# Sublayer boundaries worked tile by tile, with rows made once by GpSimd, roots by GpSimd, and transposes in four banks

## What was changed

The three loads of gains and ada biases into `rows` are replaced: while the second layer's overflow experts run, GpSimd writes the ada rows to device memory, loads them back with biases and gains spread over 96 partitions, combines them, and stores three finished rows for each of the six sublayers. In the second block GpSimd loads these rows, broadcast over 128 partitions, one sublayer ahead. At a boundary each tile of 128 tokens passes through squares (ScalarE), root (GpSimd, by `pow` with -0.5), and product and sum (VectorE) by itself. Of the first two weight pieces, ScalarE now rounds one in `after_*`, and VectorE splits the second only after the turning. The transposes write four banks, one for half a tile, without a wait between them. All other reciprocal roots except the one for the 32 head groups go to GpSimd too, and the output is stored tile by tile.

```diff
+        def root_pool(pool, n):
+            pool.wait_ge(mean_ready, roots[0] + 1)
+            nc.gpsimd.tensor_tensor(rs[:, 2, 0:n], rs[:, 0, 0:n], half[:, 0:n], ALU.pow).then_inc(root_ready, 1)
+            roots[0] += 1
+        def root_arrived(dve, t):
+            dve.wait_ge(root_ready, t.root.at(1))
+            t.add(root=1)
...
+        mod_all = masks_all[0:96, 384:384 + 8 * 64].rearrange("p (r n) -> p r n", n=64)
+        mod_sum, mod_bias, mod_pre, mod_post = mod_all[:, 0:3], mod_all[:, 3:6], mod_all[:, 6], mod_all[:, 7]
+        def mod_part(src, l, s):
+            return src[l, 3 * s * D:3 * (s + 1) * D].rearrange("(r c n) -> c r n", r=3, n=64)
+        def mod_pool(pool, o, c):
+            l, s = c // 3, c % 3
+            here = slice(16 * c, 16 * (c + 1))
+            if o == 1:
+                if c == 0:
+                    pool.wait_ge(ada_added, 1 + 5 * L)
+                if c < 4:
+                    r = ada_row(c, 0)
+                    to = mod_raw.rearrange("l (r d) -> r l d", d=D)
+                    for m in range(2):
+                        pool.dma_start(to[c + 4 * m], rows[r + m:r + m + 1, :, :]).then_inc(mod_out, 16)
+                else:
+                    h = c - 4
+                    r = ada_row(1 + h, 2)
+                    pool.dma_start(mod_raw[:, 8 * D + 512 * h:8 * D + 512 * (h + 1)],
+                                   rows[r:r + 1, :, 512 * h:512 * (h + 1)]).then_inc(mod_out, 16)
+            elif o == 2:
+                pool.dma_start(mod_bias[here], mod_part(A["ada_b_2"], l, s)).then_inc(mod_in, 16)
+            elif o == 3:
+                if c == 0:
+                    pool.wait_ge(mod_out, 16 * 10)
+                pool.dma_start(mod_sum[here], mod_part(mod_raw, l, s)).then_inc(mod_in, 16)
+            elif o == 4 and c < 2:
+                gain = A[("norm_pre_2", "norm_post_2")[c]].rearrange("l s (c n) -> (l s c) n", n=64)
+                pool.dma_start((mod_pre, mod_post)[c], gain).then_inc(mod_in, 16)
+            elif o == 4 and c == 5:
+                pool.wait_ge(mod_in, 16 * 14)
+                nc.gpsimd.tensor_tensor(mod_sum, mod_sum, mod_bias, ALU.add)
+                nc.gpsimd.tensor_scalar(mod_post, mod_post, part_weight[:, 0:1], None, ALU.mult)
+                pool.drain()
+                nc.gpsimd.tensor_scalar(mod_sum[:, 1], mod_sum[:, 1], 1.0, None, ALU.add)
+                nc.gpsimd.tensor_tensor(mod_sum[:, 2], mod_sum[:, 2], mod_post, ALU.mult)
+                pool.drain()
+                nc.gpsimd.tensor_tensor(mod_sum[:, 1], mod_sum[:, 1], mod_pre, ALU.mult)
+                pool.drain()
+            elif o == 5:
+                pool.dma_start(mod_rows[c].rearrange("r (c n) -> c r n", n=64), mod_sum[here]).then_inc(mod_stored, 16)
...
         def over_pool(pool, l):
...
+            root_pool(pool, 4)
+            root_pool(pool, NT)
             pool.wait_ge(xh_ready, l + 1)
...
+                    if l == L - 1:
+                        mod_pool(pool, o, c)
...
+            root_pool(pool, NT)
...
-        scale1 = temp[:, 0:D]
         flat = proj_all[:, :]
-        post = flat[:, 2 * N_IN - D:2 * N_IN]
-        def squares_scalar(act, t, buf):
-            act.wait_ge(dve_did, t.dve_step.at())
+        scale1, shift = (flat[:, 2 * N_IN - i * D:2 * N_IN - (i - 1) * D] for i in (2, 1))
+        post = kv_all[:, 0:D]
+        carried = temp[:, 0:NT * D].rearrange("p (t d) -> p t d", t=NT)
+        def squares_scalar(act, buf, tt, at):
+            nc.scalar.activation(temp[:, 2 * D:3 * D], buf[:, tt, :], ACT.Square, accum_out=small[:, 7, at:at + 1])
+            act.drain().then_inc(squared, 1)
+        def norm_pool(pool, k, at):
+            pool.wait_ge(squared, k + 1)
+            nc.gpsimd.tensor_scalar(rs[:, 0, at:at + 1], small[:, 7, at:at + 1], 1.0 / D, 1e-6, ALU.mult, ALU.add)
+            pool.drain()
+            nc.gpsimd.tensor_tensor(rs[:, 2, at:at + 1], rs[:, 0, at:at + 1], half[:, 0:1],
+                                    ALU.pow).then_inc(norm_ready, 1)
+        def scale_pool(pool, n):
+            if n > 0:
+                pool.wait_ge(y_new, 2 * n)
+            for dst, r in ((scale1, 1), (shift, 0)):
+                pool.dma_start(dst, mod_rows[n, r].partition_broadcast(P)).then_inc(scale_loaded, 16)
+        def post_pool(pool, n):
+            if n > 0:
+                pool.wait_ge(x_new, 2 * n)
+            pool.dma_start(post, mod_rows[n, 2].partition_broadcast(P)).then_inc(post_loaded, 16)
+        def sublayers_pool(pool):
+            pool.wait_ge(mod_stored, 16 * 6)
+            scale_pool(pool, 0)
+            post_pool(pool, 0)
+            for n, (l, s) in enumerate(SECOND):
+                for tt in range(NT):
+                    norm_pool(pool, 4 * n + tt, 2 + tt)
+                if n + 1 < len(SECOND):
+                    scale_pool(pool, n + 1)
+                if s == 1:
+                    root_pool(pool, 8)
+                for tt in range(NT):
+                    norm_pool(pool, 4 * n + 2 + tt, tt)
+                if n + 1 < len(SECOND):
+                    post_pool(pool, n + 1)
+        def before_tensor(pe, t, n):
+            projected(pe, t)
+            for g in range(4):
+                tt, b0 = g // 2, 4 * (g % 2)
+                pe.wait_ge(y_new, 2 * n + tt + 1)
+                for i in range(4):
+                    last = nc.tensor.transpose(ps[:, 4 + g, i * P:(i + 1) * P],
+                                               Y[:, tt, (b0 + i) * P:(b0 + i + 1) * P], ident[:, :])
+                last.then_inc(turned, 1)
+                t.add(turn=1)
+            pe.wait_ge(turned_lo, t.turn.at(2))
+        def before_scalar(act, t, n):
             for tt in range(NT):
-                nc.scalar.activation(temp[:, (1 + tt) * D:(2 + tt) * D], buf[:, tt, :], ACT.Square,
-                                     accum_out=small[:, 7, tt:tt + 1])
-            act.drain().then_inc(act_did, 1)
-            t.add(act_step=1, dve_step=1)
-            rsqrt_scalar(act, t, NT)
-        def root_vector(dve, t, n, width, add=1e-6):
-            t.add(act_step=1)
-            dve.wait_ge(act_did, t.act_step.at())
-            nc.vector.tensor_scalar(rs[:, 0, 0:n], small[:, 7, 0:n], 1.0 / width, add, ALU.mult,
-                                    ALU.add).then_inc(dve_did, 1)
-            t.add(dve_step=1, act_step=1)
-            dve.wait_ge(act_did, t.act_step.at())
-        BANKS = lambda k: ps[:, 2 * k:2 * k + 2, :].rearrange("p b n -> p (b n)")
-        SCALE, GAIN, GATE, POST_GAIN, SHIFT = (BANKS(k) for k in (0, 1, 3, 2, 0))
-        carried = wide[:, 0:NT * D].rearrange("p (t d) -> p t d", t=NT)
-        def before_tensor(pe, t, l, s):
-            projected(pe, t)
-            pe.wait_ge(row_used, t.row.at(1))
-            for k, r in ((0, ADAB + 3 * s + 1), (1, PRE + s), (3, ADAB + 3 * s + 2), (2, POST + s), (0, ADAB + 3 * s)):
-                if k == 3:
-                    pe.wait_ge(y_used, t.y.at(0, 2) + 2)
-                if r == ADAB + 3 * s:
-                    pe.wait_ge(row_used, t.row.at(-1))
-                for h in range(2):
-                    u = r - ADAB if r < ADAB + 8 else 8 + h
-                    which = ident[:, r:r + 1] if r < ADAB else pick2[:, u:u + 1]
-                    last = nc.tensor.matmul(ps[:, 2 * k + h, :], which.to_broadcast([P, P]),
-                                            rows[:, l, h * 512:(h + 1) * 512], start=True, stop=True)
-                last.then_inc(row_ready, 1)
-                t.add(row=1)
-            t.add(act_step=2, dve_step=2)
-            x_transpose_tensor(pe, t, Y)
-        def before_scalar(act, t, first):
-            squares_scalar(act, t, X)
-            first(act, t, split_scalar)
-            t.add(dve_step=1, row=5)
-            turn_scalar(act, t, x_groups(Y)[1])
-        def scale_vector(dve, t):
-            dve.wait_ge(row_ready, t.row.at(1))
-            nc.vector.tensor_copy(scale1, SCALE).then_inc(row_used, 1)
-            dve.drain()
-            dve.wait_ge(row_ready, t.row.at(2))
-            nc.vector.scalar_tensor_tensor(scale1, scale1, 1.0, GAIN, ALU.add, ALU.mult).then_inc(row_used, 1)
-            t.add(row=2)
-            dve.drain()
-        def before_vector(dve, t, weight, clear, first):
+                if n == 0:
+                    act.wait_ge(dve_did, t.dve_step.at())
+                else:
+                    act.wait_ge(x_new, 2 * (n - 1) + tt + 1)
+                squares_scalar(act, X, tt, 2 + tt)
+            if n == 0:
+                split_scalar(act, t)
+            split_scalar(act, t)
+            for g in range(4):
+                tt, b0 = g // 2, 4 * (g % 2)
+                act.wait_ge(turned, t.turn.at(1))
+                nc.scalar.copy(XTh[:, b0:b0 + 4, tt * P:(tt + 1) * P],
+                               ps[:, 4 + g, :].rearrange("p (b s) -> p b s", s=P)).then_inc(turned_hi, 1)
+                t.add(turn=1)
+        def before_vector(dve, t, n, clear):
```

(154 more changed lines are left out.)

40 lines of the change are left out of this document (15 added, 25 removed).

## The program it belongs to

```python
def sublayer(x, fn, g_pre, g_post, shift, scale, gate, weight):
    hmod = rms_norm(x, g_pre) * (1 + scale[:, None, :]) + shift[:, None, :]
    y = rms_norm(fn(hmod), g_post)
    return x + weight * gate[:, None, :] * y

def second_block(x, c, ada_w, ada_b, ...):
    c_act = jax.nn.silu(c)
    for i in range(DEPTH):
        mod = (c_act @ ada_w[i] + ada_b[i]).reshape(B, N_SUB, 3, D_MODEL)
        ...
        weights = (FFN_HALF, 1.0, FFN_HALF)
        for s in range(N_SUB):
            x = sublayer(x, fns[s], norm_pre[i, s], norm_post[i, s],
                         mod[:, s, 0], mod[:, s, 1], mod[:, s, 2], weights[s])
    return x
```

## Baseline

| | before |
|---|---|
| median of 3 runs (lowest to highest) | 2860.41 us (2859.42 to 2861.47) |
| the profiled execution's own time | 2854.96 us |
| its span | 2853.2 us |
| TensorE matmul busy | 2368.1 us, 83% |
| VectorE busy | 1214.0 us, 43% |
| ScalarE busy | 840.6 us, 29% |
| GpSimd busy | 136.9 us, 5% |
| mean granted TensorE clock | 0.88 of full speed |
| chain that ended last, by engine | PE 73%, DVE 12%, DMA 4%, ACT 4%, DVEq 4% |

### One profiled run, no edit

The page is one execution under the profiler, slowest core; times in us unless marked ns, Lnnn a source line. Parts: engine busy times, 40 slices in busy tenths (PEclk is TensorE's granted clock), DMA queues, the critical chain, the costliest instruction groups (busy, mean ns, idle before and its releaser), DMA issues.

```text
span 2853.2 us, 30033 instructions
## 1 busy us (share of the span) xinstructions
PE 2368.1 (83%) x11306; PEld 1625.9 (57%) x11306; DVE 1214.0 (43%) x1664; ACT 840.6 (29%) x1039; POOL 136.9 (5%) x144
## 2 busy tenths in 40 slices
PE   6877689995968779995999765799799786868997
PEld 5643444434835343442787654588588576646786
DVE  3445430004445440003455533555555556554555
ACT  3324210002324210001333322433433333233333
POOL 4000011110000011110000000000000000000000
PEclk9978899997978789998999866899899898558999
DMA  8557349994565539995454420355355243002453
GB/s 195 182 203 260 143 197 417 413 377 147 161 242 200 211 143 419 417 417 196 155 183 147 132 75 30 103 179 178 103 185 173 97 147 106 30 0 89 162 189 105
DMA packets 216512, 535.51 MB, mean 188 GB/s; under 512 B 24226, under 2 KB 63954, under 8 KB 190912
## 3 DMA queue, kind: packets, MB, share of 16 engines
q1 hardware_dynamic: 193584, 507.74, 49.7%
q0 software_dynamic: 14880, 12.90, 1.9%
q10 hardware_dynamic: 7920, 13.18, 1.3%
HBM read 602.42 MB, written 13.11 MB: 216 GB/s over the span
## 4 chain that ended last, share of the span: by engine, by line
PE 73%; DVE 12%; DMA 4%; ACT 4%; DVEq 4%; issue 3%; ACTq 0%; POOL 0%; SPq 0%; POOLq 0%
PE ps L449 14%; PE ps L450 14%; PE ps L451 14%; PE ps L1121 8%; PE ps L1144 4%; PE ps L1157 3%; DVE w_lo L427 2%; PE ps L885 2%; DMA ring<-in_ada_w 2%; PE ps L1179 2%; ACT w_hi L420 1%; PE ps L2448 1%; PE ps L1106 1%; PE ps L1543 1%; DVE temp L2528 1%
## 5 line engine op out<-in xcount | busy, mean ns | idle before, releaser
L427 DVE TENSOR_TENSOR w_lo<-ring,w_hi 128x2048 fp32r<-128x2048 f32 (+4 forms) x232 | 502.1, 2169 | 599.5 <-ACT w_hi L420 598.7
L420 ACT CAST w_hi<-ring 128x2048 fp32r<-128x2048 f32 (+4 forms) x232 | 418.2, 1807 | 666.1 <-PE ps L451 660.5
L449 PE MATMUL ps<-w_hi,XTh 128*128 128x512 f32 (+5 forms) x1248 | 481.7, 386 | 20.3 <-DVE XTl L641 11.8
L450 PE MATMUL ps<-w_lo,XTh 128*128 128x512 f32 (+5 forms) x1248 | 477.5, 383 | 0.0
L451 PE MATMUL ps<-w_hi,XTl 128*128 128x512 f32 (+5 forms) x1248 | 477.1, 382 | 0.0
L449 PEld LDWEIGHTS ps<-w_hi,XTh 128*128 128x128 f32 x1248 | 242.2, 194 | 69.4 <-DVE XTl L641 10.8
L451 PEld LDWEIGHTS ps<-w_hi,XTl 128*128 128x128 f32 x1248 | 241.9, 194 | 45.3
L450 PEld LDWEIGHTS ps<-w_lo,XTh 128*128 128x128 f32 x1248 | 242.6, 194 | 43.1
L885 PE MATMUL ps<-ring,mid 128*32 128x512 f32 x576 | 102.7, 748 | 61.8 <-DMA ring<-in_ada_w 39.0
L449 PE MATMUL ps<-w_hi,hTh 128*128 128x512 f32 x352 | 140.5, 399 | 11.2 <-DVE hTl L830 10.4
L450 PE MATMUL ps<-w_lo,hTh 128*128 128x512 f32 x352 | 139.3, 396 | 0.0
(11 more groups left out here) (444 smaller groups left out, 3328.7 us busy)
## 6 DMA issues: line engine op xcount, KB each, us to landing
moe_w<-in_w SPq DMA_DIRECT2D x144, 1024.0 KB, 10.2
ring<-in_ffn_w SPq DMA_DIRECT2D x128, 1024.0 KB, 5.1
ring<-in_ada_w SPq DMA_DIRECT2D x72, 1024.0 KB, 5.9
proj<-in_w SPq DMA_DIRECT2D x48, 1024.0 KB
ring<-in_w_in SPq DMA_DIRECT2D x32, 948.0 KB, 5.1
ring<-in_mb_w_in SPq DMA_DIRECT2D x20, 1024.0 KB, 5.2
ring<-in_ml_w_in SPq DMA_DIRECT2D x12, 1024.0 KB, 5.2
ring<-in_w_out SPq DMA_DIRECT2D x8, 1024.0 KB, 6.3
```

Of the source, the lines that this page charges most:

```text
L420: nc.scalar.copy(w_hi[:, i, 0:n], ring[:, j, 0:n]).then_inc(hi_ready, 1)
L427: nc.vector.tensor_tensor(w_lo[:, i, 0:n], ring[:, j, 0:n], w_hi[:, i, 0:n].bitcast(F32), ALU.subtract).then_inc(raw_used, 1)
L449: nc.tensor.matmul(out, sh, mh, start=start, stop=False)
L450: nc.tensor.matmul(out, sh, ml, start=False, stop=False)
```

## Forecast, written ahead of the run

The prediction took a chain of small steps, mostly on VectorE, to bound the kernel where the change acts. Gains of 50, 10, 3 and 4 us less 5 us sum to 62 us; it forecast 2800 us, range 2784 to 2824 us.

## On the chip

Change in run time: -1.8%.

| | before | after |
|---|---|---|
| median (lowest to highest) | 2859.91 us (2852.24 to 2861.47, 4 runs) | 2807.33 us (2802.88 to 2812.79, 4 runs) |
| profiled execution's own time | 2854.96 us | 2802.88 us |
| its span | 2853.2 us | 2801.1 us |
| TensorE matmul busy | 2368.1 us | 2316.6 us |
| VectorE busy | 1214.0 us | 1182.1 us |

The ratio is 0.9824, with a 95% interval of 0.9802 to 0.9846: 52.6 us less by the medians, 52.1 us less between the two profiled spans. The sum predicted was 62 us, the time predicted 2800 us.

The account below looks back on a forecast made before the run.

Parts of the forecast that it names:

- the row work: At each boundary, the VectorE operations that make the broadcast rows; claimed to leave the path, 4.9 us.
- the second round trip of the turning: At each boundary, the round trip of about 4 us behind the weight splits, in two banks; claimed to leave the path.
- VectorE's own work at the boundary behind the Mamba mixer: What stays on VectorE: 9.9 us of products and sums, one split of 2.25 us, four turns of 0.7 us; 14.9 us.
- 10 us for each of the five inner boundaries: From last eviction to next first product: about 17.5 us instead of 27.8, some 10 us each, 50 us in all.
- 2.5 us for waits on GpSimd: Added to VectorE's 14.9 us at a boundary; issuing the next gain row's load ahead of a root estimated at 1 us.
- The first boundary: The boundary entered from the layer norm; claimed to give about as much as each other boundary, 10 us.
- The end: The kernel's end, where both tiles wait for two table loads and each other; claimed to give 3 us.
- The roots in the two layers' latent projections and in the two mixers: Roots in the latent projections and the two mixers; claimed to give 1 us each, 4 us.
- The transfers between the expert gathers: Some thirty small GpSimd transfers between the second layer's expert gathers; 5 us taken off the gain.
- The feared outcome: Transfers and waits for them hold up expert gathers by over 60 us, kernel about 2870 us; slower given 0.03.

## Review

### Why the prediction held, and which of its terms did not

The main cause of the 52.6 us is that the chain of small steps between two sublayers, in which TensorE has no product to do, got shorter. The five inner boundaries went from 27.9 to 20.0 us each, 39.3 us in all, and the first one from 24.6 to 15.6 us. The largest single piece is the turning of the input, that is its transposition by TensorE and the splitting of the result into a high and a low part: with both weight splits ahead of it and two banks in place of four put back alone, the kernel took 2829.3 us, 22.0 us more.

- The prediction said that VectorE carries this chain and that the row work, one weight split, ScalarE's table loads and the second round trip of the turning leave it. The traces bear this out. VectorE's own work at the boundary behind the Mamba mixer is 14.8 us (20.2 us less 5.4 us of waits for roots); 14.9 us were predicted.
- It counted 10 us for each of the five inner boundaries, 50 us; 39.3 us were measured. This is the term that failed, and in it the step "2.5 us for waits on GpSimd", with 1 us in it for issuing the next gain row's load ahead of a root. VectorE waits 5.4 us for roots at the boundary that was read. The issue itself takes 0.6 us. But between the two operations of a root stands a drain of GpSimd, and it lasts until the load just issued has landed: the power starts 0.2 us behind the landing at all five inner boundaries, after 2.7 to 3.4 us of idle time. With the load issued behind the two roots the kernel took 2788.7 us, 18.6 us less, and the five boundaries took 16.2 us less; with the load left in its place and the root made by the power alone, without the first operation and the drain, it took 2784.2 us.
- For the same reason the row work's removal was worth less than its 4.9 us. When that much work was put back on VectorE, a boundary grew by 1.3 us, since the work filled the wait for the root that the drain held up; with the next load behind the roots, so that no root was held up, it grew by 4.6 us.
- Roots on GpSimd take longer than its operations do alone. The power takes 0.54 us where VectorE is idle and 1.34 us where a VectorE operation with two SBUF operands is under way; in the case read it ended 0.4 us behind that operation. The Trainium skill, "SBUF — State Buffer", section "SBUF: two separate sides", states that VectorE and GpSimd share a port pair under an exclusive lock that an operation holds to its end; the trace agrees, as the 0.54 and 1.34 us show. No run took VectorE's operation away by itself. VectorE then waits some 0.4 us for each second root.
- The first boundary was put at 10 us and gave 9.1; VectorE waits 3.7 us there for the scale row, whose load GpSimd issues only after the last root of the layer norm, and another 1.9 us for its first root.
- The end was put at 3 us and gave 3.4.
- The roots in the two layers' latent projections and in the two mixers were put at 1 us each, 4 us. In the latent projections VectorE's wait fell from 1.85 to 1.19 and 1.16 us, 0.7 us each. At the Mamba mixer VectorE's wait fell from 2.95 to 1.78 us, at the mLSTM from 1.83 to 1.78: about 1 us in one, nothing in the other, and some 2.6 us in all four. The power of eight columns takes 1.66 us on GpSimd, while ScalarE had loaded its first table before VectorE was ready. In the trace of the kernel before, the two functions of a root and the load between them stand so:

```profile
2622.25 0.20 ACT L670 ACTIVATE rs<-rs 128x2 f32<-128x2 f32 x1 [1.67 <-DVE rs L2081]
2622.51 1.28 ACT L672 ACT_TABLE_LOAD   x1
...
2623.81 0.20 ACT L672 ACTIVATE rs<-rs 128x2 f32<-128x2 f32 x1
```

Each load of a table is 1.28 us. The Trainium skill, "ScalarE: Activation LUTs", section "What ACT_TABLE_LOAD costs", gives 1283 ns for the load, with which the trace agrees, and about 2.66 us for a whole switch; here the second function started 1.36 us after the end of the first, so the measurement stands at half of that.
- The transfers between the expert gathers were put at 5 us. The second layer's expert stage grew from 314.5 to 320.8 us, and with the rows made ahead of it the stage was 314.0 us. The feared outcome, that they would hold up the gathers by over 60 us, didn't come. Within the stage is one drain of 9.67 us of idle time, with gathers issued ahead of it. That it ended with a landing, as at the boundaries, isn't shown: the trace has no landing of these gathers.
- No term was named for the bodies, which gave 7.5 us between the two profiled executions: the four SwiGLU bodies took 8.6 us less, the two mixers' bodies 1.1 us more. These traces don't let that be credited to the change. In the SwiGLU bodies the granted clock differs at two places only. Over the first 10 us it was 0.71, 0.75, 0.75 and 0.78 in the four bodies before the change and 0.85, 0.84, 0.84 and 0.79 after it; over the last 17.1 us it was 0.90, 0.90, 0.80 and 1.00 before and 1.00 in all four after; in between it was 1.00 in all eight. The changed kernel's six bodies took 1330.4 us, while in the kernels of the six experiments they took 1334.4 to 1339.2 us, and its profiled execution was the fastest of its four.
- So, as far as the two traces tell, the nearness of the forecast owes something to luck. The stretches other than the bodies give 44.6 us. By them alone the kernel would have taken some 2815 us, an estimate from the 2859.9 us before, which is still within the predicted range; 2807.3 us were measured, and 2800 us forecast.

What isn't settled: of the 7.9 us of a boundary, 3.8 us are the turning and 1.3 us the row work, each by undoing it alone. The row work is worth 4.6 us where no root is held up, so such pieces needn't add up. The rest, some 2.8 us, is put down to the tile by tile order and the roots without table loads together, which weren't taken apart. Nor is it settled whether the shorter boundaries have a part in the granted clock of the bodies behind them.

### What to carry to other kernels

Between two dense stages, count the serial steps of the engine that carries the chain, and take off it what can be made earlier or later; each microsecond of such a chain is a microsecond of the kernel. A drain on GpSimd was no cheap fence once that engine had issued a transfer (some 3 us of idle time in place of 0.3): issue loads behind the small operations that others wait for, or order those operations without a drain. And before crediting a removed step, look for a wait beside it that the step has been hiding in: here most of 5 us of row work would have fitted into one.

### What the runs showed that was not expected

GpSimd's drain lasted until a transfer issued by GpSimd had landed: 2.7 to 3.4 us of idle time behind a row load of 512 KB, and 0.3 us with no transfer ahead. A drain with expert gathers issued ahead of it had 9.67 us of idle time.

From first product to last eviction a SwiGLU body takes 195.3 to 196.3 us in some places and 197.5 to 199.2 us in others, over all eight profiled executions, 16 bodies of each kind. In every body of the first kind the granted clock of the last 17.1 us was 1.00, in every one of the second kind it was 0.90 or 0.80. Its last piece follows a wait of TensorE of 2.6 us, and after that same wait the products start either at the full or at the half clock. The stretches of 17.1 us that end with the last eviction of the first sublayer (in each line the busy us and instructions of PE, PEld, DVE, ACT and POOL, then the granted clock, the share of the DMA engines and GB/s), before the change:

```profile
1544.50:1561.60 17.10, 14.29 (x56) 11.01 (x55) 8.12 (x11) 2.58 (x3) 0.00 (x0) 0.90 0.57 185
```

in the changed kernel:

```profile
1540.00:1557.10 17.10, 13.57 (x60) 10.38 (x58) 9.57 (x13) 3.73 (x5) 0.06 (x1) 1.00 0.58 184
```

and in the kernel with the rows made before the experts, whose second block is the same as that of the changed kernel:

```profile
1536.50:1553.60 17.10, 13.58 (x53) 10.48 (x52) 8.06 (x11) 3.73 (x5) 0.04 (x1) 0.90 0.57 184
```

The first product behind the wait of 2.6 us, at the full clock in the changed kernel (the products behind it start 0.23 us apart) and at the half clock in the other (0.43 us apart):

```profile
1550.62 0.50 PE L455 MATMUL ps<-w_hi,hTh 128*128 128x512 f32 x1 [2.61 <-DVE hTl L843]
```

```profile
1545.62 0.79 PE L455 MATMUL ps<-w_hi,hTh 128*128 128x512 f32 x1 [2.61 <-DVE hTl L843]
```

The first 10 us of the same body differ too, in the changed kernel and in the other:

```profile
1361.60:1371.60 10.00, 9.99 (x37) 8.05 (x38) 4.65 (x3) 1.91 (x1) 0.00 (x0) 0.85 0.65 233
```

```profile
1355.50:1365.50 10.00, 9.97 (x32) 7.92 (x33) 3.94 (x2) 1.46 (x1) 0.00 (x0) 0.72 0.63 219
```

A granted clock of 0.90 is a stretch partly at 1.2 GHz and partly at 2.4 GHz, and 1.00 is all at 2.4. These two kernels run the same instructions there; the body took 195.5 us in one and 198.1 us in the other. By the granted clocks an estimate is 1.7 us for the last piece (17.1 us at 1.00 and 0.90) and 1.3 us for the first (10 us at 0.85 and 0.72), against 2.6 us measured. So a difference of 2 to 3 us in a body between two traces says nothing of a change by itself.
